# First pair of both feed-forwards: lower parts in block order, plain tiles' taps inside the pair

## What was changed

In both feed-forwards the sums of slice 0 move to the end of the norm before, the weight parts of blocks a11 and s2 go ahead of the operand's lower parts, and those are made for slices 4 to 7, then s1's weight part, then for slices 0 to 3. In `f` ScalarE copies the raw products of two plain tiles (gate 1 and value 0) from PSUM to SBUF, which frees their banks; three of the four plain tiles' taps and their two products move into the steps of the first pair. In `g` the second plain product moves into the first pair.

```diff
@@ -110,7 +110,7 @@
     "hyena_act": ("zhi", "icopy", "pmhi", "iz"),
     "hyena_dve": ("hm", "hc", "zlo", "ibut", "ilu", "pmc", "pmlo", "zmul"),
     "pair_dve": ("pu2", "pu3", "pc22", "pu4", "pc11", "pc21", "pc12", "tlo2", "tsum"),
-    "pair_act": ("hf", "thi2", "p1c"),
+    "pair_act": ("hf", "thi2", "p1c", "tcopy"),
     "attention_pe": ("score", "atturn", "values", "ocols", "ospread"),
     "attention_act": ("atexp", "athi", "store", "osq", "ohi"),
     "dm": ("dmp",),
@@ -364,6 +364,7 @@
         self.bank, self.half = Ring(4), Ring(6)
         self.pt, self.po = Ring(1), Ring(1)
         self.beside = {("f_up", 1, 1), ("g_up", 1, 1)}
+        self.copied = {(0, 1): 0, (1, 0): 1}
         self.plan()
         self.attention_places()
         splits = [j for j, (_, _, split) in enumerate(self.weights) if split in ("dve", "pool")]
@@ -691,7 +692,7 @@
             for n in range(2):
                 if (s + "_up", i, n) not in self.W:
                     self.weight((s + "_up", i, n), self.d[s + "_up"][2 * i + n], 1024, "dve")
-                free = ("cv", i, n) if conv else (("us", "um")[n], s, i)
+                free = (("tcopy" if (i, n) in self.copied else "cv"), i, n) if conv else (("us", "um")[n], s, i)
                 if (s + "_up", i, n) in self.beside:
                     self.aux_take((s + "_up", i, n), [free], [free])
                 else:
@@ -1685,6 +1686,10 @@
             hold_tmp("cv", i, n)
             e.activation(k.TMP("cv", i, n), src, ACT.Identity, bias=k.V("fdb", f), scale=k.V("fdw", 3 * f + 2)).then_inc(*k.to("cvb", i, n))
 
+        def plain_copy(i, n):
+            w.wait_ge(*k.at("cols", "xpw2", 0))
+            e.copy(k.S(k.copied[i, n]), k.ACC(s + "_up", i, n)).then_inc(*k.to("tcopy", i, n))
+
         def conv_gate(i):
             t = k.TMP("cv", i, 0)
             w.wait_ge(*k.at("cv", i, 0))
@@ -1697,17 +1702,22 @@
             made = max(made, min(n, len(PAIR_ORDER)))
 
         if conv:
-            operand_uppers(s, (0, 1))
+            operand_uppers(s, (0,))
             last_tap(0, 0)
+            uppers(2)
+            operand_uppers(s, (1,))
             last_tap(0, 1)
-            operand_uppers(s, (2, 3))
+            plain_copy(0, 1)
+            operand_uppers(s, (2,))
+            last_tap(1, 0)
+            plain_copy(1, 0)
+            operand_uppers(s, (3,))
+            uppers(4)
             conv_gate(0)
-            last_tap(1, 0)
-            uppers(4)
-            conv_gate(1)
             last_tap(1, 1)
         else:
             gate(0)
+            uppers(2)
             operand_uppers(s, range(4))
             gate(1)
             uppers(4)
@@ -1719,6 +1729,8 @@
                 hold_tmp("sg", s, i)
                 e.copy(k.TMP("sg", s, i)[:, 0:512], k.PB(s, i, 0)).then_inc(*k.to("p1c", s, i))
             uppers(n + 6)
+            if conv and i == PAIRS[0] and u == 4:
+                conv_gate(1)
             if after:
                 if conv and u < 2:
                     last_tap(after, 1 - u)
@@ -2350,6 +2362,7 @@
             summed(i)
             normed(i)
         lower(ND - 1)
+        operand_sums({"n2": "f", "n4": "g"}[n], (0,))
         split_to(k.W[keys[2]] + 2)
 
     def last_chunk(s, y, x, x_load, shift=None, hi=0, lo=0, sum_free=()):
@@ -2502,6 +2515,9 @@
         def tap(i, n, step):
             f = i + FF * n
             t, x = k.TMP("cv", i, n), k.TMP(("sg", "pv")[n], s, i) if i in PAIRS else k.ACC(s + "_up", i, n)
+            if (i, n) in k.copied:
+                x = k.S(k.copied[i, n])
+                w.wait_ge(*k.at("tcopy", i, n))
             if step == 1:
                 w.wait_ge(*k.at("cvb", i, n))
             else:
@@ -2528,24 +2544,21 @@
             return [k.TMP(name, s, i)[:, 512 * h:512 * h + 512] for name in ("sg", "pv") for h in range(2)]
 
         if conv:
-            operand_sums(s, (0, 1))
+            operand_sums(s, (1, 2, 3))
             taps(0, 0)
-            operand_sums(s, (2, 3))
-            taps(0, 1)
+            lowers(2)
             operand_lowers(s, (4, 5, 6, 7))
-            operand_lowers(s, (0, 1, 2, 3))
-            taps(1, 0)
-            lowers(4)
-            product(0)
-            taps(1, 1)
-            product(1)
-        else:
-            operand_sums(s, range(4))
-            product(0)
-            operand_lowers(s, (4, 5, 6, 7))
+            lowers(3)
             operand_lowers(s, (0, 1, 2, 3))
             lowers(4)
-            product(1)
+        else:
+            operand_sums(s, (1, 2, 3))
+            lowers(2)
+            operand_lowers(s, (4, 5, 6, 7))
+            product(0)
+            lowers(3)
+            operand_lowers(s, (0, 1, 2, 3))
+            lowers(4)
         for i, u in PAIR_ORDER:
             n = pair_place(i, u)
             after = i - 1 if i > PAIRS[0] else None
@@ -2569,6 +2582,13 @@
                         u_lower(s, f, slots)
                 combined("pc21", i, c21, c21, 5, "pu3")
             lowers(n + 6)
+            if i == PAIRS[0] and conv:
+                if u in (0, 2, 3):
+                    taps(*{0: (0, 1), 2: (1, 0), 3: (1, 1)}[u])
+                elif u in (1, 5):
+                    product(u // 5)
+            elif i == PAIRS[0] and u == 1:
+                product(1)
             if after and conv:
                 if u < 2:
                     tap(after, 1, u + 1)
```

## The computation

```python
def conv_ffn(h, w_up, dw_w, dw_b, w_down):          # "f", D_FF = 2816
    u = causal_dwconv(h @ w_up, dw_w) + dw_b         # three taps
    gt, v = jnp.split(u, 2, axis=-1)
    return (jax.nn.silu(gt) * v) @ w_down

def swiglu(h, w_gate, w_up, w_down):                 # "g", D_FF_2 = 2816
    return (jax.nn.silu(h @ w_gate) * (h @ w_up)) @ w_down
```

## Where the time went without the edit

| what | before |
| --- | --- |
| median of three runs | 3176.51 us |
| profiled execution: time / span | 3174.87 / 3173.1 us |
| granted TensorE clock, mean over the span | 0.959 |
| TensorE busy | 2970.8 us (94%) |
| VectorE busy | 2107.0 us (66%) |
| ScalarE busy | 1160.1 us (37%) |
| DMA, mean over the span | 109 GB/s |
| TensorE idle before block products (L1153), whole run | 29.7 us |
| one slice of `operand_sums` on VectorE (three operations) | 1.22 + 0.69 + 0.69 us |

### One profiled run, no edit

How to read it: one execution, slowest core, us unless ns; L and a number is a source line. 1 busy time by engine, 2 the same in 40 slices (tenths; PEclk the granted TensorE clock), 3 DMA queues, 4 the chain that set the end, 5 groups by cost and what they waited for, 6 DMA issues and landing times. The chain is left out here.

```text
span 3173.1 us, 34215 instructions
## 1 busy us (share of the span) xinstructions
PE 2970.8 (94%) x13270; PEld 2406.4 (76%) x13270; DVE 2107.0 (66%) x2407; ACT 1160.1 (37%) x1492; POOL 647.9 (20%) x318
## 2 busy tenths in 40 slices
PE   5999889879999999999999999899998899999997
PEld 3784467768888788778888877677777688888886
DVE  8698885699998776755424276577455866665445
ACT  3456544444444312233221133567323433334121
POOL 1598800033432000000200043000030122220000
PEclk7999889889999999899999999999998999999998
DMA  5104523122221545112345443532232222223242
GB/s 214 60 34 153 166 100 126 60 73 91 82 80 69 197 153 179 47 60 100 130 162 199 172 141 133 129 85 56 96 120 73 80 80 88 85 87 123 70 141 85
DMA packets 109896, 347.42 MB, mean 109 GB/s; under 512 B 12613, under 2 KB 16453, under 8 KB 109543
## 3 DMA queue, kind: packets, MB, share of 16 engines
q1 hardware_dynamic: 109736, 345.24, 32.0%
HBM read 274.41 MB, written 70.78 MB: 109 GB/s over the span
## 5 line engine op out<-in xcount | busy, mean ns | idle before, releaser
L913 PE MATMUL ps<-mainr,wh 128*128 128x512 f32 (+1 forms) x4032 | 1104.1, 390 | 17.6 <-DVE wl L2132 6.5
L913 PEld LDWEIGHTS ps<-mainr,wh 128*128 128x128 f32 x4032 | 753.8, 189 | 173.9 <-issue 20.5
L1153 PE MATMUL ps<-mainr,wh 128*128 128x512 f32 x2240 | 692.8, 391 | 29.7 <-DVE wl L2476 19.7
L913 PE MATMUL ps<-mainr,wl 128*128 128x512 f32 (+1 forms) x2016 | 644.5, 388 | 0.0
L1153 PEld LDWEIGHTS ps<-mainr,wh 128*128 128x128 f32 x2240 | 422.5, 189 | 117.9 <-issue 30.5
L913 PEld LDWEIGHTS ps<-mainr,wl 128*128 128x128 f32 x2016 | 381.2, 189 | 78.4
L1153 PE MATMUL ps<-mainr,wl 128*128 128x512 f32 x1120 | 437.1, 390 | 0.0
L1547 ACT CAST wh<-raw 128x1024 fp32r<-128x1024 f32 (+2 forms) x232 | 197.4, 855 | 565.4 <-PE ps L913 283.9
L2132 DVE TENSOR_TENSOR wl<-raw,wh 128x1024 fp32r<-128x1024 f32 (+2 forms) x184 | 196.2, 1069 | 126.1 <-ACT wh L1547 125.8
L3143 POOL TENSOR_TENSOR mainf<-raw 128x512 f32<-128x512 f32 x80 | 121.9, 1524 | 688.3 <-DVE wl L2476 330.5
L1153 PEld LDWEIGHTS ps<-mainr,wl 128*128 128x128 f32 x1120 | 211.3, 189 | 44.3
(11 more groups left out here) (302 smaller groups left out, 3925.4 us busy)
## 6 DMA issues: line engine op xcount, KB each, us to landing
raw<-in_ada_w SPq DMA_DIRECT2D x48, 512.0 KB, 5.0
raw<-in_f_up SPq DMA_DIRECT2D x44, 512.0 KB, 4.0
sc_u<-tmp SPq DMA_DIRECT2D x44, 512.0 KB, 2.6
mainf<-sc_u SPq DMA_DIRECT2D x44, 512.0 KB, 5.4
raw<-in_g_up SPq DMA_DIRECT2D x44, 512.0 KB, 3.7
raw<-in_w_in SPq DMA_DIRECT2D x40, 512.0 KB, 4.4
raw<-in_mod_w SPq DMA_DIRECT2D x32, 512.0 KB, 4.2
raw<-in_pw SPq DMA_DIRECT2D x24, 512.0 KB, 3.8
```

What stands on the lines that cost most here:

```text
L913: ins = e.matmul(out, wt[:, a:b], xs[n], start=kk == 0 and t == 0, stop=kk == kt - 1 and t == 2)
L1153: ins = e.matmul(k.PB(s, i, u), wt[:, 128 * kk:128 * kk + 128], xs, start=kk == 0 and n == 0, stop=kk == 3 and n == 2)
```

## Expected

Behind the first feed-forward's start TensorE was taken to set the pace; gains of 11 us (second feed-forward) and 11.5 us (first) sum to 22.5 us, giving 3154 us, range 3147 to 3163.

## On the chip

Faster: a run takes 0.68% less time than it did.

The changed kernel took 3152.81 us (median of six runs, 3149.22 to 3157.76) against 3174.57 us (six runs) of the kernel before: a ratio of 0.9932, 95% interval 0.9919 to 0.9945, 21.8 us less. The profiled execution took 3154.66 us with a span of 3152.9 us.

What follows compares the result with a forecast made beforehand.

Steps and rivals of the forecast that it cites:

- 11.5 and 11: First and second feed-forward: gains expected to stay, 11.5 us of 19.7 + 2.3 and 11 us of 10.0 + 2.3.
- The hole of 10.0 us: Second feed-forward, before the first block product: TensorE idle 10.02 us; block one was expected to start at once.
- the 2.3 us of half pace: First block after the hole: products at the clock's lower level, about 2.3 us lost, counted with the hole.
- some 4 us: Second feed-forward: only block three waits, for the other four lower parts and the product put between.
- its own sum: Second feed-forward: of 10.0 + 2.3 us, about 11 us should stay as gain.
- the hole closes at once: First feed-forward, before the first block product: the start should close up from a hole of 19.66 us.
- blocks two and three lose about 3 us: First feed-forward, first pair: these blocks lose about 3 us to the operand's lower parts.
- VectorE would then wait about 4.5 us for the next pair's loads: First feed-forward: the loads are issued only after the first product, now near 650 us, so VectorE waits.
- the second pair's second block would wait for its bank until about 665 us: First feed-forward, second pair: TensorE's second block is held until about 665 us by its bank.
- The way to slower: Both first pairs: small gaps hold the lower clock, 16 us per pair, 32 against 22.5, near 3186 us; slower 0.02.

## Review

### Why the prediction was right

The forecast was 3154 us, 22.5 us less, within 3147 to 3163; measured were 3152.81 us and 21.8 us less, a ratio of 0.9932 (0.9919 to 0.9945).

**The main cause.** TensorE no longer stands still in front of the first block while VectorE makes lower parts that this block does not read. Its idle time before block products fell from 29.7 to 7.4 us in the whole run, and the stretch from the last plain tile to the end of the pairs became 11.5 us shorter in the first feed-forward and 11.0 us in the second. The forecast had 11.5 and 11. In the second the order of the lower parts does it. In the first, 5.1 of the 11.5 us come from letting TensorE begin under VectorE's work, and 6.4 from VectorE reaching the first block's own weight part 5.8 us sooner.

**Second feed-forward: the order, as forecast.** The hole of 10.0 us closed and the 2.3 us of half pace behind it went too. With the old order of the lower parts put back, a hole of 7.4 us returned and the stretch grew by 9.0 us. The other 2 us belong to what that kernel kept of the change: one slice of sums ahead (2.6 us of VectorE, and its hole is 2.6 us shorter than before) and the second plain product inside the pair; no run parts them. The forecast's "some 4 us" of waiting before block three was too much, and does not fit its own sum, which charged only 1.3 us. TensorE reached block four 1.4 us behind full pace (2500.65 us plus three blocks of 12 products, at 0.68 us per three, is 2508.8 us; it began at 2510.26 us). VectorE was earlier than the forecast had it: the first four lower parts were done at 2503.06 us, before block two began, and the other four ran from the middle of block two on (2504.72 to 2509.34 us), so that block three waited for them in small steps. The total came out because the sum did not use the 4 us.

**First feed-forward: the steps and sizes were right, the cause only in part.** The forecast said that the hole closes at once, that blocks two and three lose about 3 us, that VectorE would then wait about 4.5 us for the next pair's loads, and that the second pair's second block would wait for its bank until about 665 us. Measured: no hole, block four 2.8 us behind full pace (644.47 us against 633.50 us and three blocks of 2.72 us), a wait of 4.70 us, a start at 663.70 us after 5.42 us of standing and with some 2 us of half pace behind it. But the order of the lower parts, named first as the cause, is worth little by itself here: put back alone, it brought back a hole of 8.8 us and cost the stretch 1.4 us; putting taps and products back ahead of the pair alone cost 0.2 us, which is nothing by this measure; both together cost 5.1 us.

The reason is VectorE's chain from the norm to the fourth sum of products of the first pair, which frees the bank for the second pair's second block. With the change that sum ends 29.9 us behind the last plain tile (661.56 + 1.99 against 633.67 us). At full pace TensorE would need only eight blocks of 2.72 us (seven of the first pair, one of the second), 21.8 us, to come to the same place. So by this estimate some 8 us of standing in front cost next to nothing: saved there, they come back as a wait in the second pair. With order and taps both undone the hole was 13.84 us, and the part beyond is lost. The remaining 6.4 of the 11.5 us came from VectorE itself: one slice of sums in its idle time (2.6 us) and no more standing for the first tap (3.17 us), 5.8 us less of a hole (13.84 instead of 19.66 us). The forecast did not name these two; it took the whole hole as closed by the new order and place of the work.

**What the loads cost.** The forecast put the wait for the loads among the terms that hold the second pair up. It is one, but its 4.7 us cannot be had back: with those loads issued earlier the stretch was only 1.9 us shorter and the total the same (ratio 0.9931), because GpSimd's weight sums then ran beside VectorE's operations and stretched them by 3.1 us.

**The way to slower.** The forecast's way to a slower kernel was that small gaps between blocks hold the lower clock through both first pairs. It did not come true: 1.00 was granted through the gaps of both first pairs, of 0.81 us and less. It dropped only with the 5.42 us wait, as the windows of the changed kernel show (length, then busy time of TensorE, weight loads, VectorE, ScalarE and GpSimd, then granted clock, DMA share, GB/s):

```profile
638.30:644.50 6.20, 4.76 (x17) 2.64 (x17) 6.20 (x8) 2.21 (x5) 0.00 (x0) 1.00 0.00 0
644.50:658.30 13.80, 13.78 (x61) 11.05 (x59) 9.03 (x11) 0.93 (x2) 3.55 (x3) 1.00 0.43 153
658.30:663.70 5.40, 0.00 (x1) 0.03 (x1) 5.33 (x7) 2.72 (x5) 1.97 (x2) 0.74 0.00 2
663.70:667.70 4.00, 4.00 (x10) 3.14 (x11) 4.00 (x4) 0.00 (x0) 3.30 (x3) 0.50 0.00 0
...
2500.65:2506.00 5.35, 5.35 (x25) 4.32 (x23) 5.35 (x7) 2.80 (x6) 0.00 (x0) 1.00 0.18 73
2506.00:2510.30 4.30, 3.75 (x15) 2.16 (x14) 4.30 (x5) 0.62 (x1) 1.40 (x1) 1.00 0.51 153
```

0.50 is the lower of the clock's two levels, 1.2 of 2.4 GHz. So the first feed-forward still loses some 2 us of pace behind its one wait, as it did behind its hole before.

### What to carry to other kernels

Where a second engine prepares operands in program order, ask of each operation which consumer reads it first, and put the first consumer's own small operand ahead of the long common ones; but then follow that engine's chain on to the next place where the matrix engine needs it, since a hole closed in front can return there almost in full (8.8 us of hole cost 1.4 us here). Two parts of a change that both overlap the same chain do not add: test each undone, and both. Measure the local stretch as well as the total: in the second feed-forward, three kernels with the same code there agreed to 0.02 us, while the intervals of the totals were 6 to 10 us wide. But where TensorE stood long and its clock fell, two kernels with the same code differed by 1.0 us, so ask of the measure too how well it repeats.

### What the runs showed of the hardware

With the second pair's weight loads issued earlier, a GpSimd sum of two SBUF tiles that takes 1.29 us in the changed kernel took 7.33 us (643.09 to 650.42 us) while VectorE ran a row of seven subtractions with both operands in SBUF, which themselves kept their pace (4.62 us for four, as before). Then the taps, which the change lets read from SBUF instead of PSUM, took 4.55 instead of 2.59 us beside the end of that sum and GpSimd's next sums (2.16 and 2.27 us). In the changed kernel a pair of taps that still reads PSUM kept its 2.59 us beside a GpSimd sum (659.05 and 658.54 us). The Trainium skill, page "SBUF — State Buffer", section "SBUF: two separate sides", says that a VectorE operation with two SBUF inputs and a GpSimd operation that reads SBUF share one port pair, that whichever starts first holds it for its whole instruction, and that the other blocks. The trace agrees as to who slows whom: the two slowed each other where both read two SBUF operands, and VectorE's row had begun first (642.84 us). But GpSimd lost there to a row of VectorE instructions, not to one. That a port is the cause is the page's statement; no run here shows the port itself.

The granted clock was not only low behind the long holes. With taps and products put back ahead of the pair, it fell from 1.00 to 0.50 behind two waits of TensorE of 2.2 us (0.65 and 0.70 in the mean of the windows below), while the changed kernel's gaps in the first pairs, of 0.81 us and less, left it at 1.00. The windows of the kernel with the taps put back (length, then busy time of TensorE, weight loads, VectorE, ScalarE and GpSimd, then granted clock, DMA share, GB/s):

```profile
638.80:641.00 2.20, 0.01 (x1) 0.00 (x1) 2.17 (x4) 2.20 (x5) 0.00 (x0) 1.00 0.00 0
641.00:645.00 4.00, 3.97 (x12) 3.17 (x13) 4.00 (x5) 2.09 (x3) 0.00 (x0) 0.65 0.00 0
...
654.40:658.00 3.60, 3.53 (x11) 2.84 (x12) 3.54 (x3) 2.97 (x6) 0.00 (x0) 0.70 0.55 162
```
